# Delta-rule norms of q and k folded into per-token scalars, RMS norms off ScalarE, three score banks and two output banks, in a hybrid attention block on eight Trainium2 cores

**Profile.** One profiled execution on the slowest core, in us unless ns is written; L12 is line 12 of the kernel. 1 busy time (PEld: TensorE's weight loads), 2 busy tenths in 40 slices (PEclk: granted clock), 3 DMA queues, 4 the chain that ended last, 5 costly groups with the idle time before them and its releaser, 6 DMA issues.

```text
span 3041.5 us, 53568 instructions; the slowest of 8 cores (3025.9 to 3041.5 us)
## 1 busy us (share of the span) xinstructions
PE 2420.3 (80%) x17524; PEld 1354.6 (45%) x17524; DVE 1493.3 (49%) x2843; ACT 1459.0 (48%) x3147; POOL 640.7 (21%) x831
## 2 busy tenths in 40 slices
PE   1986657777776899999939865677777768999997
PEld 1542245555554444444425322455555544444443
DVE  4468566675564621221245684766566545122122
ACT  3556646676785311211146567466767753112111
POOL 0211522322232022011011116223322220210100
PEclk9989777897897999999959896778888879999999
DMA  8011000000000876343270110000000026753432
GB/s 202 1 15 25 4 5 2 6 8 5 5 5 19 242 115 111 100 87 60 90 185 1 18 25 1 5 5 5 5 5 5 5 54 220 122 95 117 77 51 95
DMA packets 65693, 167.55 MB, mean 55 GB/s; under 512 B 8976, under 2 KB 9104, under 8 KB 64656
## 3 DMA queue, kind: packets, MB, share of 16 engines
q0 software_dynamic: 40176, 77.85, 16.1%
q1 hardware_dynamic: 25248, 86.27, 8.4%
HBM read 208.37 MB, written 33.55 MB: 80 GB/s over the span
## 4 chain that ended last, share of the span: by engine, by line
PE 57%; DVE 18%; issue 10%; ACT 9%; DMA 4%; DVEq 1%; POOL 1%; ACTq 0%; SPq 0%; POOLq 0%
PE ps L385 55%; DVE s_gacc L399 5%; ACT s_PT L388 3%; DMA s_xt<-x 2%; ACT s_junk L388 2%; ACT s_glnb L388 1%; DMA s_oxt<-x 1%; DVE s_gq L391 1%; DVE s_sm L391 1%; DVE s_gM L391 1%; DVE s_Sst L391 1%; DVEq L58 1%; DVE s_gSbf L391 1%; DVE s_gY L1198 1%; DVE s_impsum L391 1%
## 5 line engine op out<-in xcount | busy, mean ns | idle before, releaser
L388 ACT ACTIVATE s_PT<-ps 128x512 bf16<-128x512 f32 (+3 forms) x1152 | 541.2, 498 | 242.3 <-PE ps L385 230.2
L385 PE MATMUL ps<-s_hT,s_fwgu 128*128 128x512 bf16 x2816 | 612.1, 381 | 4.0 <-DVE s_hT L391 4.0
L385 PE MATMUL ps<-s_QK 96*128 96x512 bf16 (+3 forms) x1088 | 396.0, 369 | 138.0 <-ACT s_PT L388 130.6
L385 PEld LDWEIGHTS ps<-s_hT,s_fwgu 128*128 128x128 bf16 x2816 | 276.3, 98 | 339.1 <-issue 9.4
L391 DVE TENSOR_TENSOR s_factT<-ps,s_fsgt 128x512 bf16<-128x512 f32 x176 | 121.7, 691 | 486.5 <-PE ps L385 472.7
L388 ACT ACTIVATE s_fsgt<-ps 128x512 bf16<-128x512 f32 x176 | 105.1, 597 | 484.7 <-PE ps L385 484.7
L385 PE MATMUL ps<-s_Vtok,s_PT 128*128 128x65 bf16 x3296 | 302.1, 205 | 31.3 <-DVE s_onsa L391 24.2
L385 PE MATMUL ps<-s_fwd,s_factT 128*128 128x512 bf16 x1408 | 304.5, 379 | 0.0
L385 PEld LDWEIGHTS ps<-s_Vtok,s_PT 128*128 128x128 bf16 x3296 | 237.2, 107 | 140.8 <-issue 80.5
L385 PE MATMUL ps<-s_hT,s_gwb 128*128 128x512 bf16 x1024 | 240.3, 388 | 24.4 <-ACT s_gacc L388 18.5
L399 DVE SCALAR_TENSOR_TENSOR s_gacc<-s_gxbuf,s_convw,s_gacc 128x512 f32<-128x512 f32 x288 | 214.8, 765 | 35.4 <-ACT s_gacc L388 13.8
(11 more groups left out here) (214 smaller groups left out, 3974.6 us busy)
## 6 DMA issues: line engine op xcount, KB each, us to landing
s_fwgu<-wg POOLq DMA_DIRECT2D x88, 256.0 KB, 4.9
s_fwgu<-wu POOLq DMA_DIRECT2D x88, 256.0 KB, 5.7
s_xt<-x SPq DMA_DIRECT2D x32, 512.0 KB, 7.0
s_oxt<-x SPq DMA_DIRECT2D x32, 512.0 KB, 9.2
x2s<-s_ox2t SPq DMA_DIRECT2D x32, 512.0 KB, 6.3
s_fx2t<-x2s SPq DMA_DIRECT2D x32, 512.0 KB, 4.2
out<-s_fx3t SPq DMA_DIRECT2D x32, 512.0 KB, 3.0
s_fwd<-wd POOLq DMA_DIRECT2D x44, 256.0 KB, 7.0
```

The source lines that it names most:

```text
L385: return e.matmul(out, lhsT, rhs, start=start, stop=stop, skip_group_check=skip)
L388: return e.activation(out=out, in_=in_, func=func, **kw)
```

**Old kernel.**

| | before |
|---|---|
| median of 3 runs | 3060.32 us (3045.93 to 3255.68) |
| the profiled execution's own time | 3043.03 us |
| its span, slowest core | 3041.5 us (cores: 3025.9 to 3041.5) |
| mean granted TensorE clock, of full speed | 0.889 to 0.894 |
| busy: PE, DVE, ACT, POOL | 80%, 49%, 48%, 21% |

**Computes.**

```python
qkv = silu(causal_depthwise_conv(qkv, conv_w))            # 4 taps
q, k, v = split(qkv, 3)                                   # 4 heads of 128
q = l2norm(q); k = l2norm(k)                              # x * rsqrt(sum(x*x) + 1e-6)
beta = sigmoid(b); g = -exp(a_log) * softplus(a + dt_bias)
# gated delta rule in chunks of 64 tokens, q scaled by 128 ** -0.5
a = where(strict, (k*beta) @ k.T * decay, 0)
tmat = inverse(a + eye); u = tmat @ (v*beta); w = tmat @ (k*beta*exp(gc))
v_new = u - w @ S
o = (q*exp(gc)) @ S + where(incl, q @ k.T * decay, 0) @ v_new
S = S*exp(g_last) + (k*exp(g_last-gc)).T @ v_new
o = rmsnorm(o, norm_g) * silu(z)
```

**Modification.**

1. **gproj.** The tail is gone. ACT squares each q and k tile into `sqb` right behind its Silu. PE, three tiles later, multiplies each 128x128 block of `sqb` by one column of ones (four matmuls with one output column), so that the sums of squares stand per token in bank 5; the tiles of the projection have banks 0 to 4, five instead of six. DVE turns the sums into small tiles of 128x64: the norm of k goes into `beta_all`, `nbeta` and `bg_all`, that of q into an epsilon `epsq` per token, since the RMS norm of `o` that follows cancels a factor on q. `gq` stays unnormalised. What is left at the end are Ln and Exp of 128x64 on ACT, a reciprocal and three multiplications on DVE.
2. **The scan's norm.** POOL squares `ofin` (128x512), DVE sums it per head (`tensor_reduce`), POOL adds `epsq` and takes the power -0.5 (both 128x4), then makes `onb`. ACT has nothing of it left.
3. **Attention's norm.** The four Squares stay on ACT, each behind another score tile; scale, epsilon and the power -0.5 are two POOL instructions of 128x4.
4. **Banks and order.** Three score banks and two output banks; five `PT` buffers instead of four; the multiplication by the values comes three tiles behind the scores instead of two; one lane of (head, branch) pairs instead of two.

The diff, cut to its core:

```diff
-    for items in ([(0, 1), (1, 2), (2, 1), (3, 2)], [(0, 2), (1, 1), (2, 2), (3, 1)]):
+    for items in ([(h, br) for h in range(4) for br in (1, 2)],):
...
-NOB = 3
+NOB = 2
+LAG = 3
+NPT = LAG + 2
...
-            if len(late) > 2:
+            if len(late) > LAG:
...
-            if k > 0 and k % 2 == 0 and m == 8:
+            if k > 0 and k % 2 == 0 and m in (6, 8, 10, 12):
+                steps.append(("sq", k // 2 - 1, m // 2 - 3))
+            if k > 0 and k % 2 == 0 and m == 14:
                 steps.append(("rms", k // 2 - 1))
...
+        def sums(n):
+            g_act.wait_ge(e, ("sq", s, n))
+            for i4 in range(4):
+                col = ((n % 4) * 4 + i4) * 8 + n // 4
+                m_ = mm(e, ps[5][:, col:col + 1], sqb[n % 2][:, i4 * 128:(i4 + 1) * 128], ones_bf[:, 0:1], True, True)
+            m_.then_inc(*g_pe.up(("sumsq", s, n)))
+
...
+                if 3 <= n < 35:
+                    sums(n - 3)
...
-        g_act.wait_ge(e, ("x", s, 63))
-        for it in range(32):
-            g_pool.wait_ge(e, ("sq", s, it))
-            if it >= 6:
-                g_act.wait_ge(e, ("ln", s, it - 6))
-            mm(e, ps[it % 6][:], ones_bf, sqb[it % 2][:], True, True).then_inc(*g_pe.up(("sumsq", s, it)))
...
+                if n >= 2:
+                    g_pe.wait_ge(e, ("sumsq", s, n - 2))
+                g_act.wait_ge(e)
+                act(e, sqb[b][:], gq[:, cg, tb * 512:(tb + 1) * 512], AF.Square).then_inc(*g_act.up(("sq", s, n)))
...
+        g_dve.wait_ge(e, ("kss", s))
+        act(e, rk[:], rk2[:], AF.Ln).then_inc(*g_act.up("ln"))
+        g_act.wait_ge(e)
+        act(e, rk[:], rk[:], AF.Exp, scale=-0.5).then_inc(*g_act.up(("rk", s)))
...
-    STB = [0, 1]
-    OUTB = [2, 3, 4]
+    STB = [0, 1, 2]
+    OUTB = [3, 4]
...
-        r_dve.wait_ge(e, ("ofin", s, i))
-        for h in range(4):
-            r_act.wait_ge(e)
-            act(e, junk3[:], ofin[:, h, :], AF.Square, accum_out=gs[k][:, h:h + 1]).then_inc(*r_act.up("sq"))
...
+        st_ = gs[i % NSET]
+        r_pool.wait_ge(e, ("osq", s, i))
+        e.tensor_reduce(out=st_[:, 0:4], in_=osq[:], axis=AX.X, op=ALU.add).then_inc(*r_dve.up(("ssq", s, i)))
...
+        tt(e, osq[:], ofin[:], ofin[:], ALU.mult).then_inc(*r_pool.up(("osq", s, i)))
+        yield
+        yield
+        r_dve.wait_ge(e, ("ssq", s, i))
+        r_pool.wait_ge(e)
+        tt(e, gs[k][:, 4:8], gs[k][:, 0:4], epsq[:, i, :], ALU.add).then_inc(*r_pool.up("ms"))
+        r_pool.wait_ge(e)
+        tt(e, gs[k][:, 4:8], gs[k][:, 4:8], cst[:, 5:6].to_broadcast([128, 4]), ALU.pow).then_inc(*r_pool.up(("rstd", s, i)))
```

More of the change, by code:

```diff
@@ L139, in nsa_schedule @@
         values(*late.pop(0))
-    steps.append(("rms", 3))
+    steps += [("sq", 3, tq) for tq in range(4)] + [("rms", 3)]
     passing("tp", 3, 0)
@@ L225, in build_program @@
     decS = sb("decS", [128, 128], F32)
+    rk, rk2, epsq = (sb(n_, [128, NT, 4], F32) for n_ in ("rk", "rk2", "epsq"))
     eps_ap, one_ap, eps128_ap = cst[:, 0:1], cst[:, 1:2], cst[:, 4:5]
@@ L288, in build_program @@
     sqb = [al(f"sqb{i}", [128, 512], BF16) for i in range(2)]
-    lnb = [al(f"lnb{i}", [128, 512], F32) for i in range(2)]
     al = Arena(B0)
-    PT = [al(f"PT{i}", [128, 512], BF16) for i in range(4)]
+    PT = [al(f"PT{i}", [128, 512], BF16) for i in range(NPT)]
     onsa = [al(f"onsa{i}", [128, 4, 512], F32) for i in range(2)]
@@ L829, in dve_gproj @@
         vtok_copy(47)
[L830 to L834, removed]
-    STB = [0, 1]
-    OUTB = [2, 3, 4]
+        g_pe.wait_ge(e, ("sumsq", s, 31))
+        ss = ps[5][:, 0:128].rearrange("p (i c) -> p i c", c=8)
+        ts(e, rk2[:], ss[:, :, 4:8], EPS, None, ALU.add).then_inc(*g_dve.up(("kss", s)))
+        ts(e, epsq[:], ss[:, :, 0:4], EPS, EPS * 128 * 128, ALU.add, ALU.mult).then_inc(*g_dve.up("epsq"))
+        g_act.wait_ge(e, ("rk", s))
+        e.reciprocal(out=rk2[:], in_=rk2[:]).then_inc(*g_dve.up("rk2"))
+        tt(e, beta_all[:], beta_all[:], rk[:], ALU.mult).then_inc(*g_dve.up("betak"))
+        g_dve.wait_ge(e)
+        for per_token in (nbeta, bg_all):
+            tt(e, per_token[:], per_token[:], rk2[:].rearrange("p a b -> p (a b)"), ALU.mult).then_inc(*g_dve.up(("folded", s)))
+    STB = [0, 1, 2]
+    OUTB = [3, 4]
     RECB = [5, 6, 7]
@@ L972, in act_attn @@
                 a_pe.wait_ge(e, ("st", s, n))
[L973 to L977, removed]
+                if n >= NPT:
+                    a_pe.wait_ge(e, ("pv", s, n - NPT))
+                act(e, PT[n % NPT][:, c0:c1], ps[STB[n % NST]][:, c0:c1], AF.Exp, scale=0.125).then_inc(*a_act.up(("exp", s, n)))
+            elif step[0] == "sq":
+                _, c, tq = step
                 a_pool.wait_ge(e, ("sum", s, c))
@@ L981, in act_attn @@
                     a_dve.wait_ge(e, ("onbf", s, c - 1))
-                for tq in range(4):
-                    a_act.wait_ge(e)
-                    act(e, junk2[:], onsa[c % 2][:, tq, :], AF.Square, accum_out=fst[:, tq:tq + 1]).then_inc(*a_act.up("sq"))
                 a_act.wait_ge(e)
-                act(e, fst[:, 4:8], fst[:, 0:4], AF.Ln, bias=eps_ap, scale=1.0 / 512).then_inc(*a_act.up("ln"))
-                a_act.wait_ge(e)
-                act(e, fst[:, 4:8], fst[:, 4:8], AF.Exp, scale=-0.5).then_inc(*a_act.up(("rstd", s, c)))
+                act(e, junk2[:], onsa[c % 2][:, tq, :], AF.Square, accum_out=fst[:, tq:tq + 1]).then_inc(*a_act.up(("sq", s, c)))
         yield
@@ L1342, in pool_scan @@
             tt(e, Stmp[:], Sst[:], b4(decay), ALU.mult).then_inc(*r_pool.up((f"Stmp{jc}", s, i)))
-            for _ in range(4):
+            for _ in range(4 if jc == 0 else 3):
                 yield
+        r_dve.wait_ge(e, ("ofin", s, i))
+        if i:
+            r_dve.wait_ge(e, ("ssq", s, i - 1))
+        tt(e, osq[:], ofin[:], ofin[:], ALU.mult).then_inc(*r_pool.up(("osq", s, i)))
         yield
-        r_act.wait_ge(e, ("rstd", s, i))
+        yield
[4 more added lines that the diff above has]
+        tt(e, gs[k][:, 4:8], gs[k][:, 4:8], cst[:, 5:6].to_broadcast([128, 4]), ALU.pow).then_inc(*r_pool.up(("rstd", s, i)))
+        r_pool.wait_ge(e)
         if i:
```

53 lines of the change are left out of this document (22 added, 31 removed).

**Estimate beforehand.** DVE was taken to bound gproj's loop, pure path its tail, and waits the mixers. 3043 - 83 (gproj) - 72 (norms) - 33 (lead) - 16 (clock) + 16 (given back) = 2855 us, stated as 2860; range 2800 to 2935.

**Effect.** The kernel now needs 5.0% less time.

| | before | after |
|---|---|---|
| median of 4 runs each, same chip | 3054.04 us (3045.93 to 3255.68) | **2899.86 us** (2898.6 to 2901.94) |
| span by core | 3025.9 to 3041.5 us | 2880.5 to 2900.4 us |
| mean granted clock by core | 0.889 to 0.894 | 0.913 to 0.918 |

Some executions show one die at a lower clock and run longer (the 3255.68 is one of them); the ratio leaves them out and is 0.9504, with a 95% interval of 0.9473 to 0.9536: faster by 5%. The forecast was 2860 us, 6.5% faster. The time lies in the stated range, on the border between the likeliest case and the rival by which the mixers give nothing.

A forecast was written before the change was run, and what follows sets the result against it.

The forecast's parts named there:

- the rival by which the mixers give nothing: Mixers: PE only arrives sooner at what DVE and POOL are late with; only gproj's -83 stays, 2960 us, chance 0.20.
- Tail, removed: Gproj's end, last z tile to the mixers' first matmul: 49.3 us become 3.6, a gain of 45.7 us per sequence.
- Square in the loop and POOL's early squares: Gproj's loop: ACT's added Square costs 6.2 us per sequence; removing POOL's squares beside DVE's taps gains 2.2.
- The rival of a table load per Square: Gproj's loop: ACT loads tables for every Square and again for every Silu, +154 us, 3010 us, chance 0.04.
- Scan norm off ACT: Mixers, with attention's Squares spread: ACT's Squares, Ln and Exp leave the path, 36 us gained per sequence, twice -72.
- What is given back: Mixers: 5 us for output banks and 3 for DVE's sums and POOL's square, 8 us lost per sequence, twice +16.
- POOL's square: Scan's norm: 1.27 us like EA, mostly beside other work; 0 to 6 us in all, by the rule 19.
- Deeper lead: Mixers: half of some 33 us of PE's short waits for Exps goes per sequence, twice -33; bounds 0 and 33.
- Clock: Mixers: fewer, shorter waits and no slow tail ahead raise PE's granted clock to 0.86 or more, 8 us per sequence, twice -16.
- Output banks: Mixers: a third compressed output waits for a bank read two outputs ago, 5 us lost per sequence, bounds 0 to 21.
- the lead takes all (2780): Mixers: all 69.1 us of PE's waits for Exps go and the clock gives 28 instead of 8; 2780 us, chance 0.18.
- the slow power: Scan's norm on POOL: from 5.9 us each the power takes all that is gained; over 3104 us, chance 0.03.

The follow-up runs named there:

- e1: The kernel before with only gproj's part of the change (Squares in its loop, tail gone); 2962.48 us against 3043.24 of before, ratio 0.9736.
- e3: The changed kernel with two score banks, three output banks, two lanes, four PT buffers and a lead of two again, norms as changed; ratio 0.9652 to before.
- e9: The changed kernel with the scan's norm back on ACT and the transposition of onb one slot later; ratio 0.948 to before.
- e6: The changed kernel with the transposition of onb and the gate's product one slot later, behind the next scan's first product; 2833.12 us, ratio 0.9305 to before.
- e2: The changed kernel with the scan's norm back on ACT, banks, lead and attention's norm as changed; ratio 0.9509 to before.
- e5: The kernel before with only three score banks, two output banks, one lane, five PT buffers and a lead of three; ratio 0.9752 to before.
- e11: The changed kernel with a lead of two tiles and four PT buffers, keeping three score banks, two output banks and one lane; ratio 0.957 to before.
- e4: The changed kernel with the scan's power on POOL replaced by a multiplication of the same shape, output wrongly scaled; ratio 0.9401 to before.

**Why the prediction was right or wrong.**

- **Tail, removed** (-45.7 per sequence): right. 49.3 and 48.5 us became 3.4 and 3.4.
- **Square in the loop and POOL's early squares** (+6.2 and -2.2): right in sum, +3.9 (158.4 against 154.5 us). The period of 2.57 us and the 20 table loads came as described. Gproj together was -83, and e1 measured -81.
- **The rival of a table load per Square**: fell, no load stands between Silu and Square. The load in the tail takes 1.28 us and Ln follows at once, so a switch cost less than the 2.66 us weighed there.
- **Scan norm off ACT** (-36 per sequence): here the prediction failed, together with its term for what is given back. ACT's blocks left the path as said: PE's wait for Exps fell by 29 us per sequence (e1 to e3), and the scan's part is worth 27 us of time (e9 against e6) where its result is not due so early. But in the kernel as it is that move brings nothing (e2), since PE then waits for `onb` instead; both norms together bring 13.5 us without part 4 (e1 to e3). Attention's norm, moved in part, brought nothing that shows: with it and part 4 the mixers take 562.5 us (e2), with part 4 alone 558.0 (e5).
- **What is given back** (+8 per sequence): the step that was mis-sized. PE's waits other than for Exps took back 47 of the 58 us (first mixers), so the sign that the forecast named for being wrong, that they grow by as much, was nearly there. One error is "an ordinary small one about 0.2 us, inside what I took": the power takes 1.025 us, and leaving it out gives 17 us per sequence. The other is larger. PE's wait for `onb` rose from 9.4 to 28.8 us in the first mixers, and a slot more for the whole way gives 33 us per sequence, though that way is hardly longer than it was over ACT (6.1 against 5.9 us): PE comes to it 3.3 us sooner. The forecast never set the way from `ofin` to the transposition against the time at which PE would be there. The parts of the way stood in rows: POOL's square and `onb` at most 1.3 us each, the sum 0.7, two small ones, and whatever POOL has queued. Against three slots of 3.2 us these 4 to 6 us would still have seemed to fit; but in after PE is at the transposition 4.9 us after `ofin` began, not 9.6.
- **POOL's square** was taken as 1.27 us and takes 1.04. By the rule weighed there (the Trainium skill, GPSIMD Engine Reference, section 4.1: about twice as slow as VectorE) 19 us more were possible. The trace has 1.04 against 0.685 us, 1.5 times, which is what counts here, and shows the square on the path all the same, with the rest of the norm's way. What the square costs by itself was not tried.
- **Deeper lead** (-16.5 per sequence): too small for part 4. Alone it takes 37 us off (e5): 29 us of waits for Exps, less 11 more for output reads, and some 22 us of PE's busy time, which the forecast didn't look for here. That the norms' long blocks are one cost and the short waits another was read rightly: the two remove different waits, which add (e5). With the lead 52.5 us of waits were to go per sequence, and 58 went. Their sum in time stands beside 64.6 in e6 (595.4 - 530.8), where most of the wait for `onb` is gone: the mechanism was there, and its size was cut by what is given back.
- **Clock** (-8 per sequence): 0.85 instead of the 0.86 expected, yet the size was about right. PE's busy time in the first mixers fell by 427.1 - 409.5 = 17.6 us; as a mean over the eight stages of the table it fell from 428.5 to 408.0. The granted clock in the trace, laid over PE's instructions, puts 137.1 us of that busy time at the lower level, 1.2 GHz, before and 114.2 after, and half the difference, 11.5 us, is what the clock gave. The other 9 come with the lead of three: with time at the lower level counted half, PE is busy 359.9 us before, 362.1 in e3 and 360.9 in e11, which have a lead of two, but 348.6 in e5, 347.8 in e2 and 350.9 in after, which have three. The instructions are the same, in another order; why they take less is not shown, and the ends of matmuls are modelled.
- **Output banks** (+5 per sequence): the waits rose by 9.6 us, 16.7 to 26.3, within the bounds of 0 to 21. Where part 4 stands alone they rise as much (e5), and it gains 37 us all the same.
- **The rivals.** That the mixers give nothing (2960) fell with the result, as they gave 32 us each, but what was meant there, that PE arrives sooner at what DVE and POOL are late with, is what cost the 40 us: it took back part of the gain, not all. That the lead takes all (2780) was near the truth for the wait, 58 of 69 us, and far from it for the time. The mechanism of the slow power was named with its right place and with a bound of 1.3 to 1.4 us; only its price was kept out of the sum, as the rival asked for 5.9 us.

The mixers were forecast at -52.5 us per sequence and gave -31.6 (595.4 to 563.8). Twice the difference is 42 us, of a miss of 45: the sum was 2855 and the result 2900. The stretch behind them, up to ffn, is 2.3 us longer per sequence (72.6 to 74.9), which no term had and no run explains. The power alone is 31 of the 45 (e4). That the time still lies in the range owes something to luck: 9 us per sequence of PE's busy time, which no term had, came in as well.

**What to carry to other kernels.**

When waits ahead of an instruction go, its engine reaches it sooner, and what was just ready in time is late: `onb` took 5.9 us before and 6.1 after, and PE came for it after 8.2 us and then after 4.9. So when a small reduction moves to a relay of several engines, add up the whole way from its input to its consumer, queues in between included, and set it against the time at which the consumer will be there once the other gains are taken; if it doesn't fit, give the consumer a later slot before looking for a faster instruction. Read a row of waits by its count and its longest too: two edits that each leave 79.8 us of 138.0 took different waits, and together left 22.2. A large wait of an engine off the path (DVE for `EA`, 81 us) can move to other rows without moving the time.

**What the runs showed of the hardware.**

A power with four columns on POOL takes 1.025 us, a multiplication of the same shape on the same engine 0.201 us, while 128x512 squares and `onb` take 1.039: the price of an instruction with few columns hangs on its operation. POOL's 128x512 product of fp32 also differs by what it reads: 1.04 us for `osq`, which has one tile as both inputs, and for `Stmp`, whose second input is four columns, each read again and again, 1.27 for `EA`, which reads two whole tiles; the cause was not tried. On DVE the sum of 128x512 into 128x4 takes 0.682 us, as much as a 128x512 with two inputs (0.686).
